# Correction term of a split-precision attention score product contracted over 64 partitions instead of 128

## What was changed

The second rotary matmul takes only partitions 0 to 63 of `ql` and of the key stack, so it contracts over 64 partitions; its 104 output rows and its 416 or 208 columns stay. The lower halves of the two `ql` buffers are therefore no longer zeroed, and the semaphore that told TensorE of it goes.

```diff
             e.wait_ge(*P.d(f"att_q{s}_in").at(li, item))
-            if item < 2:
-                e.wait_ge(*P.c("att_zero").at(li, s))
...
                 mms(e, three(out, m.qn[s].at(0), m.kn[h % 2].at(0, ts), True, False)
                     + [(out, m.qp[s].bitcast(F32R), kpe[:, ts], False, False),
-                       (out, m.ql[s].bitcast(F32R), kpe[:, ts], False, True)]
+                       (out, m.ql[s][0:64, :].bitcast(F32R), kpe[0:64, ts], False, True)]
                     ).then_inc(*pe.tick(li, "s", item, g))
...
-       "att_o1_out", "att_pe", "att_act", "att_dve", "att_zero")
+       "att_o1_out", "att_pe", "att_act", "att_dve")
...
         e.memset(P.scan[d].old, 0.0).then_inc(*dv.tick(li, d, "old0"))
-    for s in range(2):
-        e.memset(P.att.ql[s][64:128, :], 0.0).then_inc(*P.c("att_zero").tick(li, s))
```

## The program it belongs to

```python
s = jnp.einsum('bqhd,bkhd->bhqk', qn, k_nope) + jnp.einsum('bqhd,bkd->bhqk', qp, k_pe)   # d: 128 and 64
p = jax.nn.softmax(s.astype(jnp.float32) * scale, axis=-1).astype(v.dtype)
return jnp.einsum('bhqk,bkhd->bqhd', p, v)
```

## The kernel as it stood

| what | value |
|---|---|
| median of three runs | 5401.77 us (5393.46 to 5403.3) |
| the profiled execution: its own time, its span | 5393.46 us, 5391.6 us |
| PE, matmul: busy | 4819.5 us, 89% of the span |
| PEld, weight load: busy | 4154.7 us, 77% |
| DVE / ACT / POOL busy | 61% / 40% / 24% |
| granted TensorE clock, mean of the run | 0.95 |
| the matmuls with `qp_lo` | 240, from 401.1 to 3250.6 us |

### Its profile

The page is one execution under the profiler, slowest core; times in us unless marked ns, Lnnn a source line. Parts: engine busy times, 40 slices in busy tenths (PEclk is TensorE's granted clock), DMA queues, the critical chain, the costliest instruction groups (busy, mean ns, idle before and its releaser), DMA issues. The chain is left out here.

```text
span 5391.6 us, 128874 instructions
## 1 busy us (share of the span) xinstructions
PE 4819.5 (89%) x56564; PEld 4154.7 (77%) x56564; DVE 3312.1 (61%) x5055; ACT 2134.1 (40%) x3885; POOL 1304.3 (24%) x940
## 2 busy tenths in 40 slices
PE   6989999998799957989999997799957988999999
PEld 5888888886588847878888886588845766788887
DVE  5435665557788864345665557788875465662662
ACT  2323333332188842433333332188843244232331
POOL 0012333332144510012333332144411100122221
PEclk9999999998799977989999998799978989999999
DMA  4420101003366653410101004366652101233332
GB/s 135 140 53 19 32 20 31 19 19 114 119 229 254 251 174 97 124 53 20 31 20 31 19 19 115 120 231 251 251 172 86 39 1 67 90 98 121 110 98 106
DMA packets 383087, 536.31 MB, mean 99 GB/s; under 512 B 136483, under 2 KB 306595, under 8 KB 354467
## 3 DMA queue, kind: packets, MB, share of 16 engines
q1 hardware_dynamic: 339714, 488.61, 28.3%
q0 software_dynamic: 41472, 34.21, 2.1%
q10 hardware_dynamic: 1344, 5.24, 0.3%
HBM read 573.01 MB, written 122.09 MB: 129 GB/s over the span
## 5 line engine op out<-in xcount | busy, mean ns | idle before, releaser
L280 PE MATMUL ps<-w_hi,xbT 128*128 128x512 f32 x1536 | 502.3, 398 | 18.0 <-DVE w L2437 18.0
L280 PE MATMUL ps<-hT,w_in 128*128 128x416 f32 (+1 forms) x2736 | 490.7, 338 | 9.0 <-DVE w_in L761 9.0
L280 PEld LDWEIGHTS ps<-hT,w_in 128*128 128x128 f32 x2736 | 457.3, 195 | 35.3 <-issue 29.3
L2437 DVE TENSOR_TENSOR w<-w,w_hi 128x2048 fp32r<-128x2048 f32 x192 | 429.9, 2278 | 2.2 <-ACT w_hi L2394 2.2
L1486 POOL TENSOR_TENSOR lm<-Ab,consts 116x416 f32<-116x416 f32 x240 | 254.8, 1069 | 592.0 <-PE ps L280 316.4
L2394 ACT ACTIVATE w_hi<-w 128x2048 fp32r<-128x2048 f32 x192 | 359.0, 1935 | 0.0
L280 PEld LDWEIGHTS ps<-w_hi,xbT 128*128 128x128 f32 x1536 | 289.6, 189 | 86.3 <-DVE w L2437 27.1
L280 PE MATMUL ps<-w,xbT 128*128 128x512 f32 x768 | 300.6, 391 | 0.0
L280 PE MATMUL ps<-v,pT 104*104 104x128 f32 (+1 forms) x2176 | 270.3, 280 | 28.2 <-issue 27.4
L2468 DVE TENSOR_TENSOR w<-w,w_hi 128x2048 fp32r<-128x2048 f32 x96 | 223.5, 2328 | 97.0 <-ACT w_hi L2430 97.0
L280 PEld LDWEIGHTS ps<-v,pT 104*104 104x104 f32 (+1 forms) x2176 | 248.8, 178 | 39.9 <-issue 32.4
(11 more groups left out here) (449 smaller groups left out, 11384.9 us busy)
## 6 DMA issues: line engine op xcount, KB each, us to landing
w<-in_moe_w_dram SPq DMA_DIRECT2D x192, 1024.0 KB, 10.0
w_gate<-in_w_gate_dram SPq DMA_DIRECT2D x44, 512.0 KB, 3.9
w_up<-in_w_up_dram SPq DMA_DIRECT2D x44, 512.0 KB, 3.9
w_down<-in_w_down_dram SPq DMA_DIRECT2D x44, 512.0 KB, 3.2
w_in<-in_w_in_dram SPq DMA_DIRECT2D x36, 512.0 KB, 4.3
ys<-t_ys SPq DMA_DIRECT2D x20, 832.0 KB
t_h<-x SPq DMA_DIRECT2D x30, 416.0 KB
w_out<-in_w_out_dram SPq DMA_DIRECT2D x24, 512.0 KB, 7.3
```

Source lines behind the costliest of these rows:

```text
L280: made = e.matmul(out, a, b, start=start, stop=stop)
L2437: e.tensor_tensor(w.lo, w.x, w.hf, ALU.subtract).then_inc(*P.c("moe_dve").tick(li, "w13", b, k))
```

## Expected

The prediction took TensorE to set the pace: four shape changes at 0.18 us make 0.72 us an item, 58 us for 80 items, about 48 us after idle time. It forecast 5450 us, range 5414 to 5468.

## Timing with the edit

Run time went up by 0.53%.

| | before | with the change |
|---|---|---|
| median of five runs | 5403.30 us (5393.46 to 5404.36) | 5430.42 us (5421.44 to 5434.53) |
| profiled execution: its time, its span | 5393.46, 5391.6 us | 5429.22, 5427.4 us |
| PE busy | 4819.5 us | 4878.3 us |
| DVE busy | 3312.1 us | 3310.9 us |
| granted TensorE clock, mean | 0.95 | 0.949 |

The change makes the kernel slower: the ratio is 1.0053, with a 95% interval of 1.0041 to 1.0064, so 22 to 35 us, and 27 us between the medians. The two profiled executions differ by more, 36 us, because the one before was the fastest of its five, 9.8 us under its median, and the changed kernel's only 1.2 us under its own.

The account below looks back on a forecast made before the run.

Parts of the forecast that it names:

- Halving the contracted partitions saves nothing: In TensorE's stream: a matmul's time goes by its columns, which stay, so fewer contracted partitions save nothing.
- A change of shape costs about 0.18 us, four of them an item: Around the 64-row matmuls: 0.09 us out of a shape plus 0.09 us for openly loaded weights, 0.72 us an item.
- About 10 of 58 us fall into idle time of TensorE: Over 80 items: some of the 58 us falls into PE's 20 us idle in 400, leaving about 48 us.
- The opening step: Where the change acts: TensorE, busy 379.70 of 400.00 us and issuing in order, sets the pace; lengthening its stream moves the end.
- The changes at the ends of groups 1 and 2 replace a wait that is partly there already: Between the 64-row matmul and the scan behind: an item's last two shape changes partly replace an existing wait; no separate size.
- The strongest way to the other side: 240 64-row matmuls overlap neighbours without a drain, up to 0.19 us each: some 30 us earlier, 5370 us; faster 0.05.
- The dropped zeroing and its wait: Once per layer ahead of the first item: dropping the zeroing is worth under 1 us.

## Afterwards

### Why the prediction held, and where its sum was off

The change was to contract the last of five score matmuls over 64 partitions instead of 128. It was forecast at 5450 us, slower, from 5402 us; it took 5430 us, ratio 1.0053 (1.0041 to 1.0064). The direction and the range held, and the price of an item's changes of shape with them. The size was off, 48 us forecast and 27 us measured, because the prediction had wrong how much of that price meets idle time.

**The main cause.** The kernel lost its 27 us to changes of TensorE's shape between 128-row and 64-row matmuls, in the half of the attention items (one head's tile of 104 queries each, numbered in the order of issue) that have no idle time of TensorE behind them to take the delay up. With the matmul changed in the even items alone the kernel took 5425.59 us, ratio 1.0053, which is the whole loss; in the odd items alone it took 5400.01 us, ratio 0.9999.

**Halving the contracted partitions saves nothing: right.** Contracted over 96 partitions, the matmul left the time where it was (ratio 1.0000, 0.9991 to 1.0009), and the next one still started 0.18 us behind it. And where two 64-row matmuls were issued in a row, the second added 0.20 us, about what one of 128 rows adds (0.19 us). The loss is therefore not one of a smaller contraction, but of going to and from the 64-row shape. In the Trainium skill, TensorEngine Tiling (Array Packing), Available Configurations, lists row tilings of 128, 64 and 32 rows; the run with 96 agrees with its being treated as 128.

**A change of shape costs about 0.18 us, four of them an item: right.** 0.72 us were forecast for an item, and the trace has 0.69 us, some 0.17 us for each. On the way out the 64-row matmul starts 0.09 us late, 0.28 instead of 0.19 us behind the one ahead, and the scan work behind it follows 0.08 us late, 0.36 instead of 0.28 us. The second part fits weights that load in the open: the load starts at the same moment as the matmul's record (both at 723.10 us in one item) instead of under the matmul ahead. The Trainium skill's page TensorE: Matmul & The Clock Gate, Part 2, says that weight loads are pulled ahead of matmuls in flight where row groups don't conflict or the load goes to the background buffer. The trace shows it between matmuls of 128 rows (a load at 722.63 us, its matmul at 722.82), but not across a change of shape. With the two 64-row matmuls of groups 0 and 1 put side by side, the same number of them but one way out and back fewer, the stretch of an item's first two groups fell from 2.59 to 2.25 us and the kernel took 5410.10 us (ratio 1.0021, 1.0013 to 1.0030).

**About 10 of 58 us fall into idle time of TensorE: this step failed.** The 10 us were taken, without a sum, from the mean idle time of PE (TensorE), some 20 us in 400; the prediction names no wait behind an item. The opening step, that what lengthens TensorE's stream moves the end, held for half of the items only. The idle time is not spread. In a step of the scan four items are issued, and behind two of them, the odd ones, PE waits for DVE (VectorE) for 0.5 to 0.9 us, about as long as the 0.69 us that an item gains. Here is an odd item before, in PE's timeline:

```profile
755.73 0.81 PE L280 MATMUL ps<-kn,qn 128*104 128x416 f32 x3
...
759.95 0.26 PE L280 MATMUL ps<-kpe,qp_lo 128*104 128x208 f32 x1
761.13 0.98 PE L280 MATMUL ps<-T,lm 52*52 52x52 f32 x32 [0.92 <-DVE TT L1430]
```

and the same item with the change:

```profile
762.94 0.81 PE L280 MATMUL ps<-kn,qn 128*104 128x416 f32 x3
...
767.78 0.34 PE L280 MATMUL ps<-kpe,qp_lo 64*104 64x208 f32 x1
768.33 0.98 PE L280 MATMUL ps<-T,lm 52*52 52x52 f32 x32 [0.21 <-DVE TT L1430]
```

From kn to T,lm it is 5.40 us before and 5.39 us after; the wait fell from 0.92 to 0.21 us. What sets that distance is the timeline of DVE before, which has scan work back to back:

```profile
758.39 0.59 DVE L1400 TENSOR_TENSOR kr<-kk,sig 128x416 f32<-128x416 f32 x1
758.90 0.59 DVE L1396 SCALAR_TENSOR_TENSOR hb<-hb,ei 128x416 f32<-128x416 f32 x1
759.40 0.59 DVE L1403 TENSOR_TENSOR kr<-u,ea 128x416 f32<-128x416 f32 x1
759.90 0.58 DVE L1426 TENSOR_TENSOR T<-T,ps 116x416 f32<-116x416 f32 x1
760.40 0.58 DVE L1430 TENSOR_TENSOR TT<-TT,ps 116x416 f32<-116x416 f32 x1
```

T,lm waits for TT, the last of these, and DVE's work keeps its place whatever PE does meanwhile: in the changed kernel the first of these lines starts 7.20 us later (765.59), as the item itself does (7.21 us).

Behind the other kind of odd item it is kr,hb, other scan matmuls, that waits for DVE's Ab. Before, from the item's last group on:

```profile
718.66 0.53 PE L280 MATMUL ps<-kn,qn 128*104 128x208 f32 x3
...
719.31 1.63 PE L280 MATMUL ps<-kr,hb 64*52 64x104 f32 x32
...
722.20 1.63 PE L280 MATMUL ps<-kr,hb 64*52 64x104 f32 x32 [0.48 <-DVE Ab L1411]
```

and with the change:

```profile
725.66 0.54 PE L280 MATMUL ps<-kn,qn 128*104 128x208 f32 x3
...
726.49 1.63 PE L280 MATMUL ps<-kr,hb 64*52 64x104 f32 x32
...
728.73 1.60 PE L280 MATMUL ps<-kr,hb 64*52 64x104 f32 x32
```

The two turns of kr,hb started 2.89 us apart, now 2.24 us, which takes up 0.65 us. So 20 items in each of two layers pay about 0.70 us, an estimated 28 us, and the other 40 pay almost nothing: some 27 of 55 us were absorbed, not 10 of 58.

**The changes at the ends of groups 1 and 2 replace a wait that is partly there already: this failed too.** This was the other reason for taking less than 58 us. From the matmul ahead of the 64-row one to the scan work behind it, group 1 grew by the same 0.17 us as for any other change of shape, and group 2 by 0.18 us.

**The strongest way to the other side, 64-row matmuls that overlap their neighbours without a drain: did not happen.** The matmul behind each starts 0.36 us after it, where it was 0.19 us, and the kernel took 5430 us, not 5370.

**The dropped zeroing and its wait** were put at under 1 us. The run with the change in even items alone kept both and showed the whole loss, so they are worth no more than the intervals of the two ratios leave open, an estimated 9 us. The trace of the kernel before has the four zeroings at 0.145 us each on DVE; they were not timed by themselves.

### What to carry to other kernels

Before a matmul is cut to fewer rows, look at the shapes of its neighbours in TensorE's stream. If it becomes the odd one out, each change of shape costs, here about 0.17 us against 0.19 us for the matmul itself, and nothing is won; if it must be small, put the small ones side by side, which here left 10 us of the 27.

How much of a cost on a busy engine reaches the end can't be read from its mean idle share: follow one period of the loop, find behind which pieces the engine waits and for whom, and count only the pieces that have no such wait behind them. Comparing the starts of the same piece in two traces, one after another, shows it in one table.

### What the runs showed beside that

In layer 1, just ahead of item 20, PE pauses for 1.54 us in the middle of a run of scan matmuls. The profile names no engine that it waits for; the load of a later head's keys and values is under way, issued at 2860.66 us, and the DMA engines are 0.84 busy. The stage view of the changed kernel has a mean granted clock of 0.54 and 0.61 just behind it, so mostly the lower of its two levels (1.2 of 2.4 GHz):

```profile
2862.00:2866.00 4.00, 2.59 (x99) 2.47 (x94) 1.43 (x3) 0.67 (x3) 0.30 (x1) 1.00 0.84 289
2866.00:2870.00 4.00, 3.88 (x25) 2.66 (x25) 1.18 (x2) 0.00 (x0) 0.00 (x0) 0.54 0.49 89
2870.00:2874.00 4.00, 4.00 (x69) 3.05 (x67) 0.59 (x1) 0.38 (x1) 0.00 (x0) 0.61 0.00 0
```

Before, the pause at the same place was 1.26 us and the clock stayed at 1.00, with PE busy 3.61 and 3.13 us of the 4 us stretches around it. Item 20 passed on 3.40 us to the start of the next, where the other even items pass on about 0.7 us. In layer 0 the item of the same number went the other way: it passed on 1.11 us less than before, as a pause of this kind took 1.80 us before and 0.27 us with the change. Against the usual 0.7 us that is 2.7 us more and 1.8 us less, so in this execution the two nearly cancel, and the loss does not rest on them.

With the change in even items alone, the event of layer 1 is there as well (a pause of 2.20 us, 3.39 us passed on). With the 64-row matmuls side by side the pause took 1.93 us and the clock stayed at 1.00, so its length alone does not decide whether the clock falls. What does, and whether it falls in every execution of the changed kernel, is not shown.
